# Expert loop of a mixture-of-experts layer: ring sizes of weight blocks, and which engine does the gated activation

### What is the reference?

```python
# h: RMS-normed rows; each expert's tokens are gathered into blocks of 128 rows
def expert_block(xb, e):
    gate = jnp.minimum(xb @ w_gate[e] + b_gate[e], SWIGLU_LIMIT)              # limit 7.0
    up = jnp.clip(xb @ w_up[e] + b_up[e], -SWIGLU_LIMIT, SWIGLU_LIMIT)
    act = (up + 1.0) * (gate * jax.nn.sigmoid(SWIGLU_ALPHA * gate))           # alpha 1.702
    return act @ w_down[e] + b_down[e]
# out[token] += row weight * expert_block(...)
```

### Which lines change?

The raw ring goes from 12 blocks to 6 and the split ring from 3 pairs to 6, in the same memory (144 KB per partition in both). Ahead of the loop, 6 blocks are loaded early, 3 more once the first splits are done, and 3 behind the first gather of tokens; before, 10 were loaded early and 2 more during the routing. The sigmoid reads the gate from PSUM, unclamped. DVE multiplies gate and sigmoid straight from PSUM, clamps up as before, and then one DVE operation takes the minimum of the product with 7 sigmoid(1.702 x 7) and multiplies it by up: the swish function rises up to that point, so the clamp of its argument and the clamp of its value agree. GpSimd keeps only its gathers, scatters and small copies. The places of the activation and token operations among the splits move: for instance the gate is taken after split 8 of a trip and not after split 6.

```diff
-MRAW = 12
-MSPL = 3
+MRAW = 6
+MSPL = 6
+SWISH_TOP = LIMIT / (1.0 + math.exp(-ALPHA * LIMIT))
...
-            for n in range(EARLY):
+            for n in range(MRAW):
                 ahead(n)
             sp.wait_ge(h2_ready, NT)
             sp.dma_start(h2_d.rearrange("(t p) d -> p t d", p=P), h2[:]).then_inc(h2_stored, 16)
-            sp.wait_ge(b_done, 1)
-            ahead(EARLY)
-            sp.wait_ge(wd_ready, 1)
-            ahead(EARLY + 1)
+            for n in range(MRAW, MRAW + AHEAD):
+                sp.wait_ge(m_hi_done, n - MRAW + 1)
+                sp.wait_ge(m_lo_done, n - MRAW + 1)
+                ahead(n)
 
             sp.wait_ge(listed, 16 * NT * TOPK)
             sp.dma_start(lists[:, 1:BLOCKS + 1, :], table_d.rearrange("(p b) f -> p b f", p=P)).then_inc(lists_in, 16)
             G = rounds_of(sp)
+            sp.wait_ge(xe_in, 16)
+            for n in range(MRAW + AHEAD, HEAD + CPM):
+                sp.wait_ge(m_hi_done, n - MRAW + 1)
+                sp.wait_ge(m_lo_done, n - MRAW + 1)
+                ahead(n)
             sp_matrix(sp, wu_rows, D, 1, CPM)
...
             def sigmoid(g):
-                act.wait_ge(gate_taken, g + 1)
+                act.wait_ge(m_used, chunk_no(g, CPM))
                 if not (isinstance(g, int) and g == 0):
                     act.wait_ge(act_done, g)
-                nc.scalar.activation(sg[:], gg[:], ACT.Sigmoid, scale=ALPHA).then_inc(sig_done, 1)
+                nc.scalar.activation(sg[:], ps[:, 0:2, :].rearrange("p b n -> p (b n)"), ACT.Sigmoid,
+                                     scale=ALPHA).then_inc(sig_done, 1)
...
             with act.Fori(1, G) as g:
                 for c in range(PER):
                     split(g, c)
-                    if c == 2:
+                    if c == 4:
                         take_act(g - 1)
                         take_y(g - 2, chunk_no(g, 0))
-                    if c == 7:
+                    if c == 8:
                         sigmoid(g)
-                    if c == 10:
+                    if c == 11:
                         take_x(g + 1)
...
             for n in range(2):
+                split(0, 2 * n)
+                split(0, 2 * n + 1)
                 dve.wait_ge(bias_summed, n + 1)
...
-            def take_gate(g, used):
-                dve.wait_ge(m_used, used)
+            def take_gate(g):
+                dve.wait_ge(sig_done, g + 1)
                 if not (isinstance(g, int) and g == 0):
                     dve.wait_ge(act_done, g)
-                nc.vector.tensor_scalar(gg[:], ps[:, 0:2, :].rearrange("p b n -> p (b n)"), LIMIT, None,
-                                        ALU.min).then_inc(gate_taken, 1)
+                nc.vector.tensor_tensor(gg[:], ps[:, 0:2, :].rearrange("p b n -> p (b n)"), sg[:],
+                                        ALU.mult).then_inc(gate_taken, 1)
...
+            def activate(g):
+                dve.wait_ge(up_taken, g + 1)
+                if not (isinstance(g, int) and g == 0):
+                    dve.wait_ge(a_turned, g)
+                nc.vector.scalar_tensor_tensor(ae[:], gg[:], SWISH_TOP, uu[:], ALU.min, ALU.mult).then_inc(act_done, 1)
...
             with dve.Fori(1, G) as g:
                 for c in range(PER):
                     split(g, c)
-                    if c == 2:
+                    if c == 4:
                         take_act(g - 1)
-                    if c == 6:
-                        take_gate(g, chunk_no(g, CPM))
-                    if c == 10:
+                    if c == 8:
+                        take_gate(g)
+                    if c == 11:
                         take_up(g, chunk_no(g, 2 * CPM))
+                        activate(g)
                         take_x(g + 1)
...
-            def gate_it(g):
-
-                pool.wait_ge(sig_done, g + 1)
-                nc.gpsimd.tensor_tensor(gg[:], gg[:], sg[:], ALU.mult).then_inc(gated, 1)
-
-            def activate(g):
-
-                pool.wait_ge(up_taken, g + 1)
-                pool.wait_ge(gated, g + 1)
-                if not (isinstance(g, int) and g == 0):
-                    pool.wait_ge(a_turned, g)
-                nc.gpsimd.tensor_tensor(ae[:], uu[:], gg[:], ALU.mult).then_inc(act_done, 1)
```

More of the change, by code:

```diff
@@ L267, in hybrid_encoder_layer @@
     padrec = at("padrec", 133, [P, BLOCKS, 4], I32)
[L269 to L272, removed]
+    mraw = raw + [at(f"mraw{4 + i}", kb, [P, CH]) for i, kb in enumerate((175, 183))]
+    mwhi = whi + [at(f"mwhi{2 + i}", kb, [P, CH], F32R) for i, kb in enumerate((143, 159, 71, 135))]
+    mwlo = wlo + [at(f"mwlo{2 + i}", kb, [P, CH], F32R) for i, kb in enumerate((151, 167, 79, 103))]
     xT_hi = at("xT_hi", 119, [P, KD, P], F32R)
@@ L1123, in hybrid_encoder_layer @@
         sig_done = sem("sig_done")
-        gated = sem("gated")
         up_taken = sem("up_taken")
@@ L1153, in hybrid_encoder_layer @@
         HEAD = 2 * CPM
-        assert MRAW == HEAD + CPM and PER % MRAW == 0 and PER % MSPL == 0
+        assert MRAW == MSPL < HEAD and PER % MRAW == 0
+        AHEAD = 3
         def chunk_no(g, c):
@@ L1181, in sp_matrix @@
                 n = chunk_no(g, c0 + c)
-                if not (isinstance(g, int) and g == 0 and c0 + c < MRAW):
-                    sp.wait_ge(m_hi_done, n - MRAW + 1)
-                    sp.wait_ge(m_lo_done, n - MRAW + 1)
+                sp.wait_ge(m_hi_done, n - MRAW + 1)
+                sp.wait_ge(m_lo_done, n - MRAW + 1)
                 s = slot_of(g, c0 + c, MRAW)
@@ L1207, in ahead @@
                 k = (n // HEAD) * D + (n % CPM) * KPC * P
-                sp.dma_start(mraw[n][:].rearrange("p (k f) -> p k f", k=KPC),
-                             rows[k:k + KPC * P, :].rearrange("(k p) f -> p k f", p=P)).then_inc(m_raw_in[n], 16)
-            for n in range(EARLY):
+                s = n % MRAW
+                sp.dma_start(mraw[s][:].rearrange("p (k f) -> p k f", k=KPC),
+                             rows[k:k + KPC * P, :].rearrange("(k p) f -> p k f", p=P)).then_inc(m_raw_in[s], 16)
+            for n in range(MRAW):
                 ahead(n)
@@ L1270, in split @@
                     act.wait_ge(chunk_used, NCH)
-                    if c == 2:
+                    if c == 4:
                         act.wait_ge(h2_stored, 16)
                         act.wait_ge(h2_turned, 2)
+                    if c == 5:
+                        act.wait_ge(b_done, 1)
+                        act.wait_ge(wd_ready, 1)
                 else:
@@ L1322, in act_moe @@
                 split(G, c)
-                if c == 2:
-                    take_act(G - 1)
-                    take_y(G - 2, chunk_no(G, 0))
+            take_act(G - 1)
+            take_y(G - 2, chunk_no(G, 0))
             take_y(G - 1, chunk_no(G, CPM))
@@ L1403, in dve_moe, with split @@
             nc.vector.sem_inc(wd_ready, 1)
+            def split(g, c):
+                dve.wait_ge(m_hi_done, chunk_no(g, c) + 1)
+                s, r = slot_of(g, c, MSPL), slot_of(g, c, MRAW)
+                nc.vector.tensor_tensor(mwlo[s][:], mraw[r][:], mwhi[s][:].bitcast(F32), ALU.subtract).then_inc(m_lo_done, 1)
             for n in range(2):
+                split(0, 2 * n)
+                split(0, 2 * n + 1)
                 dve.wait_ge(bias_summed, n + 1)
@@ L1409, in dve_moe @@
             G = rounds_of(dve)
[L1411 to L1414, removed]
-            def take_gate(g, used):
-                dve.wait_ge(m_used, used)
+            def take_gate(g):
+                dve.wait_ge(sig_done, g + 1)
                 if not (isinstance(g, int) and g == 0):
                     dve.wait_ge(act_done, g)
-                nc.vector.tensor_scalar(gg[:], ps[:, 0:2, :].rearrange("p b n -> p (b n)"), LIMIT, None,
-                                        ALU.min).then_inc(gate_taken, 1)
+                nc.vector.tensor_tensor(gg[:], ps[:, 0:2, :].rearrange("p b n -> p (b n)"), sg[:],
+                                        ALU.mult).then_inc(gate_taken, 1)
             def take_up(g, used):
                 dve.wait_ge(m_used, used)
-                dve.wait_ge(gated, g + 1)
+                dve.wait_ge(gate_taken, g + 1)
                 nc.vector.tensor_scalar(uu[:], ps[:, 2:4, :].rearrange("p b n -> p (b n)"), 1.0 + LIMIT, 1.0 - LIMIT,
                                         ALU.min, ALU.max).then_inc(up_taken, 1)
+            def activate(g):
[3 more added lines that the diff above has]
+                nc.vector.scalar_tensor_tensor(ae[:], gg[:], SWISH_TOP, uu[:], ALU.min, ALU.mult).then_inc(act_done, 1)
             def take_x(g):
@@ L1438, in take_act @@
                                         aT2_hi[:].rearrange("p k t -> p (k t)").bitcast(F32), ALU.subtract).then_inc(a_lo, 1)
-            for c in range(HEAD):
+            for c in range(4, HEAD):
                 if c == MSPL:
@@ L1443, in dve_moe @@
                 split(0, c)
-                if c == 6:
-                    take_gate(0, CPM)
```

(6 more changed lines are left out.)

### What does the profiler show before the change?

One profiled execution on the slowest core, in us unless ns is written; L12 is line 12 of the kernel. 1 busy time (PEld: TensorE's weight loads), 2 busy tenths in 40 slices (PEclk: granted clock), 3 DMA queues, 4 the chain that ended last, 5 costly groups with the idle time before them and its releaser, 6 DMA issues.

```text
span 2144.3 us, 25280 instructions
## 1 busy us (share of the span) xinstructions
PE 1915.5 (89%) x8851; PEld 1538.4 (72%) x8851; DVE 1512.2 (71%) x1076; ACT 1211.8 (57%) x1052; POOL 528.8 (25%) x352
## 2 busy tenths in 40 slices
PE   6999989978899995699999999999999999999980
PEld 5888877756667872477777777777777777777770
DVE  4221322278676436599999898999989899998974
ACT  4222432388554212377777767767676776767661
POOL 0000000122331003333333332333333233333312
PEclk9999999978899996799999999999999999999995
DMA  5443336421122435499999999999999999999925
GB/s 181 138 146 108 119 103 173 158 67 59 50 69 103 162 123 201 173 343 348 348 353 351 352 342 356 348 346 350 348 357 335 358 350 343 351 344 358 337 103 210
DMA packets 182881, 523.39 MB, mean 244 GB/s; under 512 B 23539, under 2 KB 47254, under 8 KB 181814
## 3 DMA queue, kind: packets, MB, share of 16 engines
q1 hardware_dynamic: 168118, 487.88, 62.9%
q0 software_dynamic: 14720, 34.92, 4.2%
HBM read 500.95 MB, written 39.62 MB: 252 GB/s over the span
## 4 chain that ended last, share of the span: by engine, by line
PE 54%; DVE 17%; issue 16%; ACT 9%; DMA 1%; POOL 1%; DVEq 0%; SPq 0%; ACTq 0%; POOLq 0%
PE ps L1685 14%; PE ps L1688 7%; DVE wlo L1414 5%; PE ps L447 4%; PE ps L448 4%; PE ps L449 4%; PE ps L454 4%; PE ps L455 4%; PE ps L456 4%; ACT whi L1276 3%; ACT mwhi L1276 3%; DVE mwlo L1414 2%; DVE xT_lo L1432 2%; DVE gg L1420 2%; PE ps L1665 1%
## 5 line engine op out<-in xcount | busy, mean ns | idle before, releaser
L1414 DVE TENSOR_TENSOR wlo<-mraw,whi 128x2048 fp32r<-128x2048 f32 x160 | 448.7, 2805 | 44.2 <-ACT whi L1276 44.2
L1276 ACT ACTIVATE whi<-mraw 128x2048 fp32r<-128x2048 f32 x160 | 306.0, 1913 | 170.7 <-PE ps L1688 170.7
L406 DVE TENSOR_TENSOR wlo<-raw,whi 128x2048 fp32r<-128x2048 f32 (+2 forms) x48 | 105.1, 2192 | 306.3 <-ACT whi L400 305.9
L400 ACT ACTIVATE whi<-raw 128x2048 fp32r<-128x2048 f32 (+2 forms) x48 | 88.0, 1836 | 289.2 <-PE ps L449 158.6
L1414 DVE TENSOR_TENSOR wlo<-raw,whi 128x2048 fp32r<-128x2048 f32 x96 | 219.7, 2289 | 35.2 <-ACT whi L1276 34.1
L1276 ACT ACTIVATE whi<-raw 128x2048 fp32r<-128x2048 f32 x96 | 184.3, 1921 | 94.1 <-PE ps L1688 93.9
L1414 DVE TENSOR_TENSOR mwlo<-mraw,mwhi 128x2048 fp32r<-128x2048 f32 x96 | 219.2, 2283 | 25.8 <-ACT mwhi L1276 25.8
L1276 ACT ACTIVATE mwhi<-mraw 128x2048 fp32r<-128x2048 f32 x96 | 184.4, 1920 | 46.8 <-PE ps L1688 46.8
L1685 PE MATMUL ps<-whi,xT_hi 128*128 128x512 f32 x644 | 206.0, 401 | 0.0
L1685 PE MATMUL ps<-wlo,xT_hi 128*128 128x512 f32 x644 | 199.0, 390 | 0.0
L1688 PE MATMUL ps<-whi,xT_lo 128*128 128x512 f32 x644 | 199.0, 390 | 0.0
(11 more groups left out here) (305 smaller groups left out, 4147.3 us busy)
## 6 DMA issues: line engine op xcount, KB each, us to landing
mraw<-in_w_down SPq DMA_DIRECT2D x128, 1024.0 KB, 6.1
mraw<-in_w_gate SPq DMA_DIRECT2D x124, 1024.0 KB, 7.3
raw<-in_w_up SPq DMA_DIRECT2D x124, 1024.0 KB, 6.9
raw<-in_w_in SPq DMA_DIRECT2D x24, 1024.0 KB, 5.2
ybuf<-y_scratch SPq DMA_DIRECT2D x8, 1024.0 KB, 11.9
raw<-in_w_uq SPq DMA_DIRECT2D x18, 256.0 KB, 3.8
qkT_scratch<-ostage POOLq DMA_DIRECT2D x4, 1024.0 KB, 8.6
gT_scratch<-ostage POOLq DMA_DIRECT2D x4, 1024.0 KB, 6.0
```

The lines of the kernel that those rows point to most:

```text
L400: nc.scalar.activation(whi[n % SPL][:, 0:per * w], raw[n % RAW][:, 0:per * w], ACT.Copy).then_inc(hi_done, 1)
L406: nc.vector.tensor_tensor(wlo[n % SPL][:, 0:per * w], raw[n % RAW][:, 0:per * w], whi[n % SPL][:, 0:per * w].bitcast(F32), ALU.subtract).t ...
L1276: nc.scalar.activation(mwhi[slot_of(g, c, MSPL)][:], mraw[slot_of(g, c, MRAW)][:], ACT.Copy).then_inc(m_hi_done, 1)
L1414: nc.vector.tensor_tensor(mwlo[s][:], mraw[r][:], mwhi[s][:].bitcast(F32), ALU.subtract).then_inc(m_lo_done, 1)
```

### How fast was the old version?

| what | value |
|---|---|
| median of 3 runs | 2149.17 us (2145.22 to 2149.86) |
| profiled execution, its span | 2144.3 us |
| PE busy in the span | 1915.5 us (89%) |
| DVE busy | 1512.2 us (71%) |
| ACT busy | 1211.8 us (57%) |
| POOL busy | 528.8 us (25%) |
| DMA, mean over the span | 244 GB/s |

### What did the forecast say?

TensorE at 35.9 us a trip was taken to become the bound once its waits for VectorE splits went. Gaining 1.35 us a trip, or 42 us over 31 trips, and 2 us at the end gave 2105 us, range 2088 to 2136.

### Faster or slower?

New time over old: 0.9687, so faster.

The changed kernel takes 2082.49 us (median of 4 runs, 2080.25 to 2087.39) against 2149.52 us before (4 runs): a ratio of 0.9687, 95% interval 0.9669 to 0.9704, so 67 us less. The time forecast was 2105 us, with a range from 2088 to 2136 us. The profiled execution has a span of 2085.4 us.

A forecast was written before the change was run, and what follows sets the result against it.

The forecast's parts named there:

- more pairs were the part that counts: Expert loop: six pairs let VectorE run up to five blocks ahead at the activation, so its pauses no longer reach TensorE.
- TensorE would become the bound: Expert loop: with the pauses gone, TensorE's 35.9 us a trip sets the time, against 37.5 us before.
- TensorE needs 35.9 us of a trip: Expert loop: TensorE busy 191.39 of 200 us, so 35.9 us of a 37.5 us trip, losing 1.6 us.
- only 1.35 us of the 1.6 would be gained: Expert loop: of TensorE's 1.6 us wait a trip, 1.35 us counted as gained, or 42 us over 31 trips.
- splits would all come near 2.3 us without the GpSimd products: VectorE splits in the loop: taking both GpSimd products away should bring all near 2.3 us; one group had mean 2.8.
- one stretched split in a trip: VectorE in the loop: one split of each trip is stretched, to 3.52 us, beside GpSimd's products.
- 33.5: VectorE's work a trip: stays near 33.5 us, with about 1.2 us of new work added and splits shortened.
- DMA was not the limit: Weight loads: blocks land 7.3 us after issue, about 2.4 in flight with twelve slots, though TensorE's pace wants 366 GB/s.
- six raw blocks leave two or three to spare: Raw ring: six slots hold 2.4 blocks in flight, one in the split and two or three to spare.
- the rival that the raw ring is too small: Loads pause whenever VectorE stops splitting for the activation; a 38.3 us trip, about 2175 us; slower given 0.11.
- the end would gain 2 us: End of the kernel: the last activation finishes sooner on VectorE than on GpSimd, counted as 2 us.

### Why was the prediction right on the mechanism and wrong on the size?

The main cause, shown: the kernel before waited once a trip for the split of the last block, since three split pairs did not let ScalarE and VectorE run far enough ahead of TensorE, and a fourth pair takes the wait away. With all else held (6 raw blocks, the old activation on GpSimd, the old order), three pairs took 2150.4 us and four took 2084.4 us; the change took 2082.5 us, from 2149.5.

- That more pairs were the part that counts, and that TensorE would become the bound: right. TensorE is busy in 200.00 of 200 us of the loop afterwards. Six were not needed for it: the changed kernel with four pairs took 2084.9 us.
- That TensorE needs 35.9 us of a trip: this is the step that failed, a mis-sized term. It came from a busy time of 191.39 in 200 us of the kernel before, 37.54 us a trip. The trip without waits takes 35.34 us. Busy time counts pipelined matmuls to their modelled end, so the row of the late block reports 1.68 us idle, where its first matmul started 1.85 us after it was due (1621.60 against 1619.75, two steps of 0.23 us behind the matmul before it at 1619.30). And from the first token transpose to the second down block 3.85 us passed before the change and 3.61 us after it, without any idle time in the rows. So 2.2 us a trip were to be had, not 1.6: 17 us over 31 trips.
- The busy time of the weight loads follows the trips, that of the matmuls does not. The loads were busy for 155.00 of 200 us before and 164.77 after: a ratio of 0.941, and the trips stand as 35.34 to 37.54, also 0.941. The matmuls' 191.39 to 200.00 is 0.957. The Trainium skill, "Perfetto Trace Analysis", section "Identifying the Most-Contended Engine", says that matmul busy time is no good measure of how close TensorE is to its limit and that the busy time of the weight loads is; this trace agrees.
- That only 1.35 us of the 1.6 would be gained: a discount with no row behind it, and nothing was lost to it. It cost 8 us of the forecast. The two together make 25 us; less the 2.9 us that the start lost, that is about the 22.5 us by which 2105 us missed 2082.5 us.
- That splits would all come near 2.3 us without the GpSimd products: right (2.29 us). But it was no part of the gain. With the old activation beside the new rings the kernel took 2080.5 us, though splits were still stretched to 3.7 us. Only with three pairs do they matter: the new activation alone took 2124.2 us, 27 us below the kernel before in those runs (2151.3 us). I had seen one stretched split in a trip; there were two, 3.68 and 3.58 us. The page before had it: 160 splits of one group at a mean of 2.805 us are 2.6 us more a trip than at 2.29 us. So VectorE's work came to 32.7 us a trip (184.99 of 200 us), and not 33.5.
- That DMA was not the limit, since a block landed in 7.3 us while twelve slots were there: right. It went from 350 to 371 GB/s with a busy share of 0.96. That six raw blocks leave two or three to spare was a little bold. A block is held for its load, its copy and its split, 7.8, 1.9 and 2.3 us, which at one block in 2.9 us keeps about four of them busy; the count had one block for copy and split together, and they hold 1.4. With four raw blocks the kernel took 2118.7 us, 36 us more, with loads on the chain of waits. So the rival that the raw ring is too small did not come true at six blocks, but it is real at four.
- That the end would gain 2 us: it gained 2.2. The start, which the sum left out, lost 2.9 us in the one pair of traces.

### What carries over to other kernels?

Where a late producer costs the bound engine 2 us once a trip, and all engines have less than a trip's work, a buffer more at the right stage can be worth more than shorter work: here one pair brought 66 us, and 1.5 us less of VectorE work a trip 27 us of the same wait. Ask of each ring how many blocks its circle keeps busy (here 7 to 8 us of load, 1.9 us of copy and 2.3 us of split against one block in 2.9 us, so about four raw blocks), and move memory from the ring that is full of waiting data to the one that keeps its consumer waiting. Take the time that TensorE needs from the steps between matmul starts, and not from matmul busy time; between two kernels compare the busy time of the weight loads.

### What did the runs show of the hardware?

VectorE splits and GpSimd instructions hold each other up in both directions. In the loop before, a split of two SBUF operands took 3.68 us beside a GpSimd product and 2.28 us alone. It lost about the time for which the product was still running: 1.40 us for the 1.53 us until 1609.22, and in the second case 1.30 us for the 1.43 us until 1619.39. At the start of the changed kernel four splits were moved beside the 16 indirect DMA issues of the routing, and a fifth fell beside the last of them. This is the timeline of the first two:

```profile
854.39 0.96 POOL L1533 DMA_INDIRECT table_scratch<-rec,rowidx  x1 [0.30 <-issue]
...
855.43 4.49 DVE L1415 TENSOR_TENSOR wlo<-raw,whi 128x2048 fp32r<-128x2048 f32 x2 [3.96 <-ACT whi L1284]
...
855.65 2.90 POOL L1533 DMA_INDIRECT table_scratch<-rec,rowidx  x1 [0.30 <-issue]
```

An issue takes 0.96 us, and 2.90 us beside the splits (1.90 to 2.98 us for the five that were held up); all 16 together took 20.0 us before (840.83 to 860.88) and 27.4 us after. Most of that came back: from there to the first token transposes 15.6 us passed before and 10.3 us after, where the index copy and the issue of the first gather had no split beside them (0.19 and 1.09 us in place of 1.64 and 2.27). The Trainium skill, "SBUF — State Buffer", section "Who interferes with whom", says that a VectorE instruction with two SBUF inputs contends with a GpSimd instruction that reads SBUF; the stretched splits agree with it.
